# Bf16 weight tables in DRAM for two feed-forward stages and a merge stage on eight cores

## The diff under test

- Feed-forward 1 casts its weights in the first group only, on the GpSimd queue; each cast tile is stored from SBUF to a bf16 table in DRAM whose rows are whole tiles, and groups 2 to 8 load their tiles from the tables on the SyncE queue. Feed-forward 2 loads all its tiles from tables.
- The tables of merge and of feed-forward 2 are cast from DRAM to DRAM by 33 transfers during attention, three behind each of eleven loads of attention weights.
- The token rows go to the GpSimd queue in both kinds of stage, and the weights to SyncE's.
- Merge has two buffers of state-space rows and one of the residual; the multiplication with `wout` of a group comes behind the first column block of the next one.
- The down projection of a group may begin with the last four activations still to come, and the feed-forward stages clear their semaphores behind a barrier at their end, with a second barrier behind that.

The diff, cut:

```diff
-def ffn(k, n, src, dst, wg, wu, wd, ncol, mix):
+def ffn(k, n, src, dst, raw, tab, ncol, mix):
...
+    def loaded(kind, w, per):
+
+        if cast and w < per:
+            return s[f"c{kind}{w % 2}"], 16 * (w // 2 + 1)
+        return s[f"{kind}w{w % 2}"], 16 * ((w - per if cast else w) // 2 + 1)
...
-                            T.wait_ge(s[f"gw{w % 2}"], 16 * (w // 2 + 1))
+                            T.wait_ge(*loaded("g", w, 6))
...
-                            T.wait_ge(s["act"], NJ * g + NJ)
+                            T.wait_ge(s["act"], NJ * g + NJ - 4)
                         for kc in range(NJ):
+                            if m == 0 and kc == NJ - 4:
+                                T.wait_ge(s["act"], NJ * g + NJ)
...
+            def load(g):
+                if g >= 2:
+                    G.wait_ge(s[f"st{g % 2}"], 16 * (g // 2))
+                    if mix:
+                        G.wait_ge(s["mh"], 8 * (g - 1))
+                G.dma_start(out=xg[g % 2][:, :, :], in_=srcv[:, :, g * 512:g * 512 + 512]).then_inc(s[f"xg{g % 2}"], 16)
+
+            load(0)
+            if cast:
+                for jb in range(6):
+                    cols = WID[jb]
+                    if jb >= 2:
+                        G.wait_ge(s["gate"], jend(jb - 2))
+                        G.wait_ge(s[f"gt{jb % 2}"], 16 * (jb // 2))
+                    G.dma_start(out=gw[jb % 2][:, :, 0:cols],
+                                in_=wgv[:, :, jb * 512:jb * 512 + cols]).then_inc(s[f"cg{jb % 2}"], 16)
+                    if jb >= 2:
+                        G.wait_ge(s["up"], jend(jb - 2))
+                        G.wait_ge(s[f"ut{jb % 2}"], 16 * (jb // 2))
+                    G.dma_start(out=uw[jb % 2][:, :, 0:cols],
+                                in_=wuv[:, :, jb * 512:jb * 512 + cols]).then_inc(s[f"cu{jb % 2}"], 16)
+                    if jb == 3:
+                        load(1)
+                for d in range(4):
+                    if d >= 2:
+                        G.wait_ge(s["dn"], 2 * d - 2)
+                        G.wait_ge(s[f"dt{d % 2}"], 16 * (d // 2))
+                    G.dma_start(out=dw[d % 2][:, :, :],
+                                in_=wdv[:, :, d * 256:d * 256 + 256]).then_inc(s[f"cd{d % 2}"], 16)
+            else:
+                load(1)
             for g in range(NG):
+                if 1 <= g < NG - 1:
+                    load(g + 1)
+                G.wait_ge(s["res"], 8 * g + 8)
+                G.dma_start(out=dstv[:, :, g * 512:g * 512 + 512], in_=xg[g % 2][:, :, :]).then_inc(s[f"st{g % 2}"], 16)
+            G.wait_ge(s["st0"], 64)
+            G.wait_ge(s["st1"], 64)
+
+        def sync():
+            if cast:
+                for jb in range(6):
+                    cols = WID[jb]
+                    Y.wait_ge(s[f"cg{jb % 2}"], 16 * (jb // 2 + 1))
+                    Y.dma_start(out=tg[jb, :, :, 0:cols], in_=gw[jb % 2][:, :, 0:cols]).then_inc(s[f"gt{jb % 2}"], 16)
+                    Y.wait_ge(s[f"cu{jb % 2}"], 16 * (jb // 2 + 1))
+                    Y.dma_start(out=tu[jb, :, :, 0:cols], in_=uw[jb % 2][:, :, 0:cols]).then_inc(s[f"ut{jb % 2}"], 16)
+                for d in range(4):
+                    Y.wait_ge(s[f"cd{d % 2}"], 16 * (d // 2 + 1))
+                    Y.dma_start(out=td[d], in_=dw[d % 2][:, :, :]).then_inc(s[f"dt{d % 2}"], 16)
+            for g in range(1 if cast else 0, NG):
                 for jb in range(6):
                     w = 6 * g + jb
                     cols = WID[jb]
+                    if cast and g == 1:
+                        Y.wait_ge(s[f"gt{jb % 2}"], 48)
+                        Y.wait_ge(s[f"ut{jb % 2}"], 48)
                     if w >= 2:
-                        G.wait_ge(s["gate"], jend(w - 2))
-                    G.dma_start(out=gw[w % 2][:, :, 0:cols],
-                                in_=wgv[:, :, jb * 512:jb * 512 + cols]).then_inc(s[f"gw{w % 2}"], 16)
+                        Y.wait_ge(s["gate"], jend(w - 2))
+                    Y.dma_start(out=gw[w % 2][:, :, 0:cols], in_=tg[jb, :, :, 0:cols]).then_inc(s[f"gw{w % 2}"], 16)
                     if w >= 2:
-                        G.wait_ge(s["up"], jend(w - 2))
-                    G.dma_start(out=uw[w % 2][:, :, 0:cols],
-                                in_=wuv[:, :, jb * 512:jb * 512 + cols]).then_inc(s[f"uw{w % 2}"], 16)
+                        Y.wait_ge(s["up"], jend(w - 2))
+                    Y.dma_start(out=uw[w % 2][:, :, 0:cols], in_=tu[jb, :, :, 0:cols]).then_inc(s[f"uw{w % 2}"], 16)
                 for mp in range(4):
                     d = 4 * g + mp
+                    if cast and g == 1:
+                        Y.wait_ge(s[f"dt{d % 2}"], 32)
                     if d >= 2:
-                        G.wait_ge(s["dn"], 2 * d - 2)
-                    G.dma_start(out=dw[d % 2][:, :, :],
-                                in_=wdv[:, :, mp * 256:mp * 256 + 256]).then_inc(s[f"dw{d % 2}"], 16)
-
-        def sync():
-            def load(g):
-                Y.dma_start(out=xg[g % 2][:, :, :], in_=srcv[:, :, g * 512:g * 512 + 512]).then_inc(s[f"xg{g % 2}"], 16)
-
-            load(0)
-            for g in range(NG):
-                if g + 1 < NG:
-                    if g >= 1:
-                        Y.wait_ge(s[f"st{(g - 1) % 2}"], 16 * ((g - 1) // 2 + 1))
-                        if mix:
-                            Y.wait_ge(s["mh"], 8 * g)
-                    load(g + 1)
-                Y.wait_ge(s["res"], 8 * g + 8)
-                Y.dma_start(out=dstv[:, :, g * 512:g * 512 + 512], in_=xg[g % 2][:, :, :]).then_inc(s[f"st{g % 2}"], 16)
-            Y.wait_ge(s["st0"], 64)
-            Y.wait_ge(s["st1"], 64)
+                        Y.wait_ge(s["dn"], 2 * d - 2)
+                    Y.dma_start(out=dw[d % 2][:, :, :], in_=td[mp]).then_inc(s[f"dw{d % 2}"], 16)
 
...
-    k.nc.all_engine_barrier()
+    k.end_stage(s)
...
+                if v >= 1:
+                    for to, of in late[3 * v - 3:3 * v]:
+                        G.dma_start(out=to, in_=of).then_inc(s["tab"], 16)
+            G.wait_ge(s["tab"], 16 * len(late))
...
-        x1g = [k.sbuf(f"x1g{i}", [128, 8, 512], F32, st) for i in range(2)]
-        yng = k.sbuf("yng0", [128, 16, 512], BF16, st)
+        x1g = k.sbuf("x1g", [128, 8, 512], F32, st)
+        yng = [k.sbuf(f"yng{i}", [128, 16, 512], BF16, st) for i in range(2)]
...
+            for g in range(8):
+                for m in range(8):
+                    column(g, m)
+                    if m == 0 and g >= 1:
+                        out(g - 1)
+            out(7)
...
+            def residual(g):
+                V.wait_ge(s["x1"], 16 * (g + 1))
+                for m in range(8):
+                    V.wait_ge(s["po"], 8 * g + m + 1)
+                    V.tensor_tensor(out=x1g[:, m, :], in0=P[4 + (8 * g + m) % 3], in1=x1g[:, m, :],
+                                    op=ALU.add).then_inc(s["mx"], 1)
...
-            G.dma_start(out=wout[:, :, :], in_=woutv[:, :, :]).then_inc(s["wout"], 16)
...
             def loads(g):
                 tc = slice(g * 512, g * 512 + 512)
                 if g >= 2:
-                    Y.wait_ge(s[f"xs{g % 2}"], 16 * (g // 2))
-                Y.dma_start(out=x1g[g % 2][:, :, :], in_=x1v[:, :, tc]).then_inc(s[f"x1{g % 2}"], 16)
+                    G.wait_ge(s["pa"], 8 * (g - 1))
+                G.dma_start(out=og[g % 2][:, :, :], in_=oTv[:, :, tc]).then_inc(s[f"og{g % 2}"], 16)
                 if g >= 2:
-                    Y.wait_ge(s["pa"], 8 * (g - 1))
-                Y.dma_start(out=og[g % 2][:, :, :], in_=oTv[:, :, tc]).then_inc(s[f"og{g % 2}"], 16)
+                    G.wait_ge(s["pb"], 8 * (g - 1))
+                G.dma_start(out=yng[g % 2][:, :, :], in_=ynv[:, :, tc]).then_inc(s[f"yng{g % 2}"], 16)
 
             loads(0)
+            G.dma_start(out=x1g[:, :, :], in_=x1v[:, :, 0:512]).then_inc(s["x1"], 16)
+            loads(1)
             for g in range(8):
                 tc = slice(g * 512, g * 512 + 512)
+                G.wait_ge(s["mx"], 8 * g + 8)
+                G.dma_start(out=x2v[:, :, tc], in_=x1g[:, :, :]).then_inc(s["xs"], 16)
+                if g + 2 < 8:
+                    loads(g + 2)
+                G.wait_ge(s["xs"], 16 * (g + 1))
                 if g + 1 < 8:
-                    loads(g + 1)
-                if g >= 1:
-                    Y.wait_ge(s["pb"], 8 * g)
-                Y.dma_start(out=yng[:, :, :], in_=ynv[:, :, tc]).then_inc(s["yng"], 16)
-                Y.wait_ge(s["mx"], 8 * g + 8)
-                Y.dma_start(out=x2v[:, :, tc], in_=x1g[g % 2][:, :, :]).then_inc(s[f"xs{g % 2}"], 16)
-            Y.wait_ge(s["xs0"], 64)
-            Y.wait_ge(s["xs1"], 64)
+                    G.dma_start(out=x1g[:, :, :], in_=x1v[:, :, g * 512 + 512:g * 512 + 1024]).then_inc(s["x1"], 16)
+
+        def sync():
+            for w in range(32):
+                mp, ws = w % 4, w % 2
+                if w >= 2:
```

(178 more changed lines are left out.)

9 lines of the change are left out of this document (removed).

## The program it belongs to

```python
def swiglu(h, w_gate, w_up, w_down):
    return (jax.nn.silu(h @ w_gate) * (h @ w_up)) @ w_down
...
    x = x + 0.5 * swiglu(rmsnorm(x, ffn1_norm[l]), ffn1_w_gate[l], ffn1_w_up[l], ffn1_w_down[l])
    h = rmsnorm(x, mix_norm[l])
    proj = h @ w_in[l]                                          # (B, S, IN_COLS)
    q, k, v, z, xBC, dt_raw, g_attn, g_ssd = jnp.split(proj, split_at, axis=-1)
    a = attention_branch(q, k, v, q_norm[l], k_norm[l]) @ w_attn_branch[l]
    s = ssd_branch(z, xBC, dt_raw, conv_w[l], conv_b[l], dt_bias[l], a_log[l],
                   d_skip[l], ssd_norm[l]) @ w_ssd_branch[l]
    merged = jax.nn.sigmoid(g_attn) * a + jax.nn.sigmoid(g_ssd) * s
    x = x + merged @ w_out[l]
    x = x + 0.5 * swiglu(rmsnorm(x, ffn2_norm[l]), ffn2_w_gate[l], ffn2_w_up[l], ffn2_w_down[l])
```

## Where the time went without the edit

| what | value |
|---|---|
| time, median of 2 runs | 6083.3 us (5948.32 and 6218.27) |
| profiled execution, own time | 5912.48 us |
| its span, slowest core | 5910.9 us |
| TensorE matmul busy | 4635.7 us, 78% |
| VectorE, ScalarE, GpSimd busy | 40%, 35%, 8% |
| transfers | 589.68 MB; GpSimd's casting queue takes 49.8% of the 16 DMA engines' span, the other main queue 16.4% |

### One profiled run, no edit

The page is one execution under the profiler, slowest core; times in us unless marked ns, Lnnn a source line. Parts: engine busy times, 40 slices in busy tenths (PEclk is TensorE's granted clock), DMA queues, the critical chain, the costliest instruction groups (busy, mean ns, idle before and its releaser), DMA issues. The chain is left out here.

```text
span 5910.9 us, 76227 instructions; the slowest of 8 cores (5839.8 to 5910.9 us)
## 1 busy us (share of the span) xinstructions
PE 4635.7 (78%) x26960; PEld 2171.9 (37%) x26960; DVE 2336.3 (40%) x3152; ACT 2067.2 (35%) x3219; POOL 444.9 (8%) x482
## 2 busy tenths in 40 slices
PE   7888889788888737757757767738787878888899
PEld 3333334355555423323323323313333333333333
DVE  2222222178888925545545545532222212211111
ACT  1112222167677625646645646621010111111110
POOL 1111111100000000000000000001111101111110
PEclk9999999899999858868878878869898989999988
DMA  9999999711111034453333443369999989999998
GB/s 143 154 155 156 160 154 159 100 12 12 19 19 12 8 37 48 52 62 50 54 58 50 55 62 54 55 116 157 178 147 179 131 141 146 153 154 155 156 149 128
DMA packets 796398, 589.68 MB, mean 100 GB/s; under 512 B 57056, under 2 KB 741216, under 8 KB 795488
## 3 DMA queue, kind: packets, MB, share of 16 engines
q0 software_dynamic: 591200, 391.21, 49.8%
q1 hardware_dynamic: 204832, 193.60, 16.4%
HBM read 887.35 MB, written 71.83 MB: 162 GB/s over the span
## 5 line engine op out<-in xcount | busy, mean ns | idle before, releaser
L171 PE MATMUL ps<-f_h,f_uw 128*128 128x512 bf16 x2816 | 709.7, 398 | 133.5 <-DMA f_uw<-w_u 133.5
L187 PE MATMUL ps<-f_act,f_dw 128*128 128x512 bf16 x2816 | 661.2, 399 | 82.3 <-DMA f_dw<-w_d 76.3
L166 PE MATMUL ps<-f_h,f_gw 128*128 128x512 bf16 x2816 | 691.9, 390 | 15.7 <-DVE f_h L255 15.6
L274 DVE TENSOR_TENSOR f_act<-f_sg,ps 128x512 bf16<-128x512 bf16 x352 | 242.2, 688 | 1134.8 <-PE ps L171 1061.0
L241 ACT ACTIVATE f_sg<-ps 128x512 bf16<-128x512 f32 x352 | 209.5, 596 | 1032.3 <-PE ps L166 1031.9
L171 PEld LDWEIGHTS ps<-f_h,f_uw 128*128 128x128 bf16 x2816 | 280.9, 101 | 505.8 <-issue 224.9
L187 PEld LDWEIGHTS ps<-f_act,f_dw 128*128 128x128 bf16 x2816 | 284.9, 102 | 456.6 <-issue 188.4
L166 PEld LDWEIGHTS ps<-f_h,f_gw 128*128 128x128 bf16 x2816 | 282.7, 100 | 375.0 <-issue 81.7
L814 PE MATMUL ps<-hT,wx 128*128 128x512 bf16 x1024 | 271.6, 428 | 115.9 <-DMA wx<-w_in 112.0
L1161 PE MATMUL ps<-yng,wsb 128*128 128x512 bf16 x1024 | 247.1, 397 | 143.1 <-DMA yng<-ynT 131.7
L986 DVE TENSOR_TENSOR xdt<-ps,dt_tok 128x512 bf16<-128x512 bf16 x128 | 88.2, 689 | 627.7 <-PE ps L836 627.6
(11 more groups left out here) (162 smaller groups left out, 6792.2 us busy)
## 6 DMA issues: line engine op xcount, KB each, us to landing
f_dw<-w_d POOLq DMA_DIRECT2D x64, 1408.0 KB, 15.9
f_gw<-w_g POOLq DMA_DIRECT2D x80, 1024.0 KB, 16.3
f_uw<-w_u POOLq DMA_DIRECT2D x80, 1024.0 KB, 25.1
acsrow<-acsT SPq DMA_DIRECT2D x128, 512.0 KB, 14.2
wsb<-w_sb POOLq DMA_DIRECT2D x32, 1024.0 KB, 13.9
f_xg<-xT SPq DMA_DIRECT2D x8, 2048.0 KB, 19.9
x1T<-f_xg SPq DMA_DIRECT2D x8, 2048.0 KB, 18.9
ynT<-ynb POOLq DMA_DIRECT2D x32, 512.0 KB, 7.0
```

The costliest lines, as they stand in the source:

```text
L166: i = T.matmul(pg, gw[w % 2][:, c, ms], H[:, c, :], start=c == 0, stop=c == 7)
L171: i = T.matmul(pu, uw[w % 2][:, c, ms], H[:, c, :], start=c == 0, stop=c == 7)
L187: i = T.matmul(P[4 + m % 2], dw[d % 2][:, kc, m2 * 128:m2 * 128 + 128], act[:, kc, :], start=kc == 0, stop=kc == NJ - 1)
L274: V.tensor_tensor(out=act[:, j, :], in0=sg[j % 2][:, :], in1=P[(j % 2) * 2 + 1], op=ALU.mult).then_inc(s["act"], 1)
```

## Measured

The kernel now needs 6.6% less time.

The kernel takes 5555.81 us in the median of 11 runs (5488.07 to 5881.46), the kernel before 6007.93 us (10 runs). The ratio of the two kernels is 0.9342, with a 95% interval of 0.9285 to 0.94: 6.6% faster. The profiled execution took 5486.72 us and has a span of 5485.2 us on its slowest core, core 6, where before had 5910.9 us on core 5.

What follows compares the result with a forecast made beforehand. It took TensorE's waits for casting weight loads and state-space rows, and the clock they cost, as the bound. Gains of 434 us less 75 and 20 us gave about 340 off 5911; it predicted 5,590 us, range 5,450 to 5,770.

Steps and rivals of the forecast that it cites:

- the stores of the first group: First feed-forward group: 17.3 MB stored before buffers are refilled, costing 57 us, or 75 us with chained waits.
- merge: Merge: the second buffer of state-space rows frees 132 us of TensorE's waiting for those rows.
- the clock: Both feed-forward stages: with fewer waits the clock gives back 0.009 us on 7,900 matmuls, 70 us.
- the waits for weights go, in 15 of 16 groups: Both feed-forward stages: up and down tile waits freed in 15 of 16 groups, about 197 us.
- half the bytes and on long runs together: Weight loads: bf16 tables with half the bytes and long runs land inside the 14 us of a tile's matmuls.
- the feed-forward terms: Both feed-forward stages: about 197 us of weight waits and 70 us of clock gained, 75 us paid for stores.
- merge's start: Start of merge: plain loads free about 35 of the 49.6 us wait for gate weights.
- the late casts: Attention: late casts, together with stage barriers, cost 20 us as an estimate.
- The rival: Both feed-forward stages and merge: lower clock, 0.26 us a matmul, about 5,950 us; chances 0.04 within 2%, 0.02 slower.

## Looking back

### Why the prediction was right, and where it was off

**The forecast.** It said 5,590 us, within 5,450 to 5,770 us, from a sum of gains of about 340 us off a span of 5911. Measured were 5555.81 us in the median and 5486.72 us in the profiled execution, whose span is 426 us shorter. The direction and the place of the gain were right. That the time lies within 34 us of the median is closer than its terms were: the sum itself gives 5,571 us, the median is of executions up to 5881 us, and the profiled one is 103 us below the forecast. One term was too large (the stores of the first group), one too small and wrong in its reason (merge).

**Main cause.** The kernel before cast all weights of both feed-forward stages from f32 on every load, in each of 8 groups, with the DMA engines full (share 1.02 and 0.98) and up tiles landing in 25 us, where the matmuls of a gate and an up tile take 14. Bf16 tables halve the bytes and need no cast: an up tile lands in 8.8 us, the share is 0.5, and the waits for up and down tiles fall from 209.8 to 37.0 us, all but 0.9 of them in the first group. The two stages became 243 us shorter, 57% of the gain; some 36 us of it are not the change's (see the clock, below). The other large part is merge, 159 us shorter, for a reason of its own (below).

**Right: the waits for weights go, in 15 of 16 groups.** Forecast 197 us; loads of up and down tiles from tables are waited for 0.9 us in all. A wait that the forecast did not have takes some of it back: gate matmuls wait 22.9 us for VectorE's activations.

**Which property of the tables.** The forecast rested on half the bytes and on long runs together. Bf16 tables in the row-major shape of the weights, read in runs of 1 KB and 512 B, gave feed-forward 2 the same 949 us as tables by tile, and loading the tile tables on GpSimd's queue 947 us. F32 tables by tile, cast on load, left it at 1030 us, between 1113 before and 949 after. So half the bytes without a cast are enough; which of the two does it is not shown. Long runs were not needed for bf16, and are the likely reason of the 83 us gained where f32 was still being cast.

**Right: the clock.** Forecast 70 us for both feed-forward stages, from a stretch at a clock of 0.99 and 0.219 us a matmul against one at 0.95 and 0.228 us. On cores 0 to 3 the matmuls of groups 2 to 8 of feed-forward 1 were busy 27 to 36 us less than before, and those of feed-forward 2 34 to 45 us less (973.7 us before and 929.4 after on core 0): 62 to 77 us in all. The slowest core seems to say 110 us (837.69 us in place of 867.48, and 926.31 in place of 1006.53). But cores 4 and 5 of the kernel before were granted 0.81 from about 5700 us to their end, with matmuls of 0.262 us, while TensorE hardly paused. On core 5 all waits for weights behind 5680 us came to 4.5 us, so that stretch is not the price of the waits, and no tables gave it back. Core 5's matmuls took 36 us more in this stage than core 0's, about 28 of them behind 5690 us (784 matmuls at 0.263 us). Why these two cores were held back is not shown.

**Too large: the store of the tables in the first group.** Forecast 75 us. The second group began at 208.8 us in place of 162.8: 46 us. Waits for cast tiles in that group came to 39.8 us (19.6 for up, 16.5 for down, 3.7 for gate tiles), the longest 13 us, against 7.2 us before. The rest is clock: its 545 matmuls were busy 137.0 us at 0.88, before 123.1 us at 0.97. That the stores are what delayed the tiles fits (a cast down tile landed in 29.8 us, in the first group before in 17.8), but no run left them out. Together the feed-forward terms came to 267 - 75 = 192 us in the forecast and 243 us in the measurement, some 207 with core 0's matmul time of feed-forward 2 in place of core 5's.

**Too small, and wrong in its reason: merge.** The forecast gave all 132 us of waiting for the state-space rows to the second buffer. Merge is 159 us shorter on the slowest cores, 27 us more than forecast, of which about 17 us are clock (629.77 us for 2816 matmuls before, 0.2236 each; after 0.2176, from 598.83 us for 2752). The median of the eight cores fell by 174 us, as the others had waited longer for the rows. But with one buffer, casting loads and nothing changed except that SyncE asks for the rows when the buffer is free and not 25 us later behind a store and two loads, merge already took 716 us in place of 831. The missing step was to read SyncE's order of requests, not only the wait and its transfer. And the tables matter here through a second step: with merge in its old order they bring 3 us (828), while without them the new order takes 796 us, since the wait moves to the weights; the two together take 657. Neither part's worth can be added to the other's. The second buffer's own part is not measured. With the early request alone 27 us of waits were left that it and the later `wout` could remove (12.3 for the rows, 14.7 for `merged`), an estimate of the most that they bring beyond it.

**Right: merge's start.** About 35 us were forecast of the 49.6 us wait for gate weights; the gap from the last state-space projection to the first gate matmul fell by 34.5 us, with 14.5 us of that wait left.

**Right: the late casts cost little.** 20 us were set aside for them and for the barriers; attention became 4.5 us and the state-space stages 6.5 us longer.

**The rival.** The danger named was that TensorE would be held to a lower clock once it runs without pauses, at 0.26 us a matmul. In the profiled execution that did not come: in feed-forward 2 it was busy 926 of 937 us at 0.99, on the 2.4 GHz level. The Trainium skill, "TensorE: Matmul & The Clock Gate" (Part 1), tells of a limiter that takes a die to 13/16 of the clock under dense matmuls on three or more of its cores; all eight cores ran feed-forward 2 in 948.1 to 949.5 us in this profile, so it did not act in that stage here. That clock does occur: with merge put back to its old order and feed-forward 2 left as it is, cores 2 to 5 ran that stage in 1139 to 1148 us at 0.81 (core 3: 1120.1 us for 4288 matmuls, 0.261 each), and the other four in 948 to 949 us at 0.99. So the danger's 0.26 us a matmul is what that clock costs, and what decides when it comes stays open.

### What to carry to other kernels

If weights are cast on every load and the DMA share stands at 1.0, store them once in the narrow type; here neither the layout of the bf16 table nor the queue changed the stage's time. Before a wait is put down to a missing buffer or to traffic, compare the moment at which the buffer came free with the moment of the request on its queue: a request in the wrong place in an in-order queue looks just like a slow transfer. Where two limits lie close together, the worth of lifting one is found only with the other lifted too, so test both corners. Before a gain in matmul time is put down to shorter waits, compare the cores: one core alone can carry a stretch at a lower clock that has nothing to do with the change.

### What the runs showed of the hardware that was not expected

- A plain load hardly needs long runs at this rate, while casting loads landed sooner by tile: f32 tiles went from 25.1 us to land (median over both stages before) to 18.1 us when laid out by tile. Bf16 tiles of feed-forward 2 landed in 8.4 (gate) and 11.1 us (up) by tile and in 9.7 and 9.8 us row-major, on SyncE's queue.
- GpSimd's queue moved 1 MB bf16 tiles as fast as SyncE's: 8.0 and 8.6 us.
- Small pauses cost clock too, but less than half of their own length: in feed-forward 2 of the kernel before, 106 us of waiting for up and down tiles on core 0 went with 44 us of slower matmuls, and 127 us on core 1 with 34 us.
- The clock of 0.81 is a matter of cores and stretches, not only of load: eight cores ran 930 us of nearly unbroken matmuls at 0.99, while two cores of the kernel before fell to 0.81 in its last 200 us, in a stage in which they had paused for about 100 us.
